# An encoder block on eight cores: first feed-forward in three parts, weights in a ring of eight places

## The chip, the cores and the metric

The kernel runs on all 8 cores of one Trainium2 chip. Each core computes the output of its own 64 of the 512 positions; what every core needs of all positions (the first feed-forward, k and v) it computes itself. There is no traffic between cores. The metric is the device time in microseconds of the slowest core; smaller is better. The engines are TensorE (PE; its weight loads stand as PEld), VectorE (DVE), ScalarE (ACT), GpSimd (POOL) and SyncE (SP), which issues nearly every DMA.

## What is computed

All in float32, with x of 512 positions by 1024 features, d_ff = 2816 and a memory of 256 rows:

```
h = x + 0.5 * (silu(rms(x) @ w1_gate) * (rms(x) @ w1_up)) @ w1_down
n = rms(h); q | k | v | f | gate_f | gate_a = split(n @ w_in)
y = (sigmoid(gate_f) * (fourier(f) @ w_fb) + sigmoid(gate_a) * (attention(q, k, v) @ w_ab)) @ w_out
h = h + y
h = h + cross_attention(rms(h), rms(mem))
h = h + 0.5 * (silu(rms(h) @ w2_gate) * (rms(h) @ w2_up)) @ w2_down
out = rms(h) * g_final
```

q and k get a per-head RMS norm and a rotation by position tables (rope_cos, rope_sin), which are loaded from memory.

## The kernel before, in words

**The stream.** All weights lie in one array `stream` of chunks of up to 1 MiB (128 partitions x 2048 columns), in the order in which TensorE uses them. SP issues one DMA for each chunk, in that order and on one queue (`load`, line 399). A chunk goes to a landing place `raw[b]`; the place is given out by `places` (line 133) as a ring: `SLOT[c]` is the place of chunk c and `BEFORE[c]` the chunk that had it last. SP waits until TensorE has used `BEFORE[c]` (`chunk_used`), or, for a place that served something else until then, for the semaphore in `SLOT_FREE`. Since SP goes by the order, a chunk that must wait holds up all behind it. RING = 6 places exist from the start, 48 KiB of each partition; further places open after the first feed-forward, where its operands were (21 places in all).

**First feed-forward, k and v: the split stage.** These products have two operands split into a high part and a low part in the type fp32r. ACT makes the high part of a chunk (`hi_through`, line 481; four places `w_hi`), DVE subtracts and leaves the low part where the raw chunk was (`lo_through`, line 804). `product` (line 356) then issues three matmuls (hi x hi, hi x lo, lo x hi) of 128x128 by 512 positions. A pair j of chunks gate_up1_j gives two tiles of 128 hidden features: PE does `project` for the gate (ps_a) and for up (ps_b), 48 matmuls each; DVE scales the gate, ACT takes Silu, DVE scales up and multiplies (`product` semaphore), ACT makes the high part `ff_hi`, DVE the low part `ff_lo`.

The 11 pairs are done in two halves, of 6 and 5 pairs. After each half comes its down-projection: for each of 4 pairs p of output tiles, two chunks (down1_half_p, 6 or 5 tiles of hidden features each); PE accumulates over both chunks in ps_c or ps_d, and DVE adds half of it to `h` (line 914). Before the first chunk PE waits for the `ff_lo` that it needs alone, so it covers the last pair's steps on DVE and ACT. In the second half ACT and DVE also make, for each finished tile of `h`, the operands of the next norm (`high`, `square`, `low`, `add_squares`). Then PE does `project_new` for k (chunk 38), tile by tile.

**After that.** Products for the core's own positions take the raw chunk as it landed (`piece`, line 1298: 16 matmul instructions for a chunk of 1 MiB). The order on PE after k is: turn h tiles 0 and 1 (`turn_features`, four transposes each, into `h_turned`), unit q0 with the turning of the norm factors between its two chunks, q1, v in eight steps (`v_feature`), the other turns, positions, then gates, attention and branches, `w_out`, cross-attention, and the second feed-forward: 22 chunks of ffn2 and 13 of down2. The final norm and the store follow.

**Tables.** rope_cos and rope_sin (256 KB each) are issued by ACT on its own DMA queue, after the first pair's gate chunk of the second half, since that half has only 10 tiles of `ff_hi` and leaves F + 20 to F + 24 free. `mem` (1 MiB) is issued by SP in the stream, behind chunk `MEM_WITH`.

**Memory.** F is the region of `ff_hi` and `ff_lo`, 24 KiB each. Later it holds kq, head_a, partner, rope, v_rows and, in F + 32 to F + 48, `h_turned`. `h` lies in 0 to 16 KiB, `k_both` and `q_hi` follow in its place.

Of the kernel before, what the change touches and what calls it, by code (L numbers as in the profile page):

```python
# [25 lines left out]
P = 128  # L26
CORES = 8
TOKENS = 512
# [20 lines left out]
HALF_PAIRS = (range(0, 6), range(6, FF_PAIRS))  # L49
HALF_SPLIT = (6, 5)  # L50
# [15 lines left out]
for _h in range(2):  # L66
    for _j in HALF_PAIRS[_h]:
        _chunks(f"gate_up1_{_j}", (D_TILES, COLS), (D_TILES, COLS))
    for _p in range(DOWN_PAIRS):
        _chunks(f"down1_{_h}_{_p}", (HALF_SPLIT[_h], COLS), (HALF_SPLIT[_h], COLS))  # L70
# [59 lines left out]
RING = 6  # L130


def places(count, extra):
# [3 lines left out]
    for c in range(N_CHUNKS):  # L137
        free[0:0] = [(count + i, None) for i in range(extra.get(c, 0))]
        count += extra.get(c, 0)
        b, last = free.pop(0)  # L140
        slot.append(b)
        before.append(last)
        free.append((b, c))
# [4 lines left out]
SLOT, BEFORE = places(RING, {FIRST["gf0"]: 3, FIRST["gf0"] + 3: 1, FIRST["yf0"] - 1: 3, FIRST["ya0"] + 1: 1, FIRST["ya1"]: 1,  # L148
# [10 lines left out]
def encoder_block(nc, xT, memT, stream, gains, head_gains, rope, channel_dft, position_dft, identity,  # L159
                  final_gain, out_tokens):  # L160
    with ExitStack() as ctx:
# [5 lines left out]
        def sem(name):  # L167
# [37 lines left out]
        ff_hi = at("ff_hi", [P, 12, TOKENS], F, F32R)  # L205
        ff_lo = at("ff_lo", [P, 12, TOKENS], F + 24, F32R)
# [11 lines left out]
        k_both = at("k_both", [P, 2, 2, TOKENS], 4, F32R)  # L218
        q_hi = at("q_hi", [P, D_TILES, 2, OWN], 0, F32R)
# [38 lines left out]
        raw_kib = [*(16 + 8 * b for b in range(RING)), F + 24, hi_kib[2], hi_kib[3], hi_kib[0], X, X + 8, X + 16,  # L258
                   hi_kib[1], F + 8, F + 32, 0, 8, F, F + 16, F + 40]
# [24 lines left out]
        def turned_bank(u):  # L284
# [49 lines left out]
            ("chunk_used", FIRST["k"]), ("chunk_used", HI_LAST[2] + 1), ("chunk_used", HI_LAST[3] + 1),  # L334
            ("chunk_used", FIRST["k"] + 1), ("v_features", 1),
            ("v_features", 2), ("v_features", 3), V_USED, ("q_lo", 2), ("zt_full", 2),
            ("scores", N_HEADS // 2), ("scores", N_HEADS // 2), ("pv", N_KV), ("pv", N_KV),
            ("chunk_used", FIRST["cv"] + 1))))

        MEM_WITH = SLOT.index(15)  # L340
# [89 lines left out]
        def _(pool):  # L430
# [10 lines left out]
            pool.wait_ge(S["h_new"], 2 * D_TILES)  # L441
# [36 lines left out]
        def _(act):  # L478
# [55 lines left out]
            for half in range(2):  # L534
                if half == 1:
                    act.wait_ge(S["chunk_used"], FIRST[f"gate_up1_{HALF_PAIRS[1][0]}"])
                    act.dma_start(rope_cos[:, :], rope[0]).then_inc(S["rope_loaded"], 16)
                    act.dma_start(rope_sin[:, :], rope[1]).then_inc(S["rope_loaded"], 16)
                for j in HALF_PAIRS[half]:
# [6 lines left out]
                    two = slice(2 * (j - HALF_PAIRS[half][0]), 2 * (j - HALF_PAIRS[half][0]) + 2)  # L546
                    copy(ff_hi[:, two, :], up_t[:, :, :]).then_inc(S["ff_hi"], 1)
                for p in range(DOWN_PAIRS):
                    hi_through(FIRST[f"down1_{half}_{p}"] + 3)
                    if half == 1:  # L550
                        if p == DOWN_PAIRS - 1:
                            hi_through(FIRST["k"] + 2)
                        for d in (2 * p, 2 * p + 1):
                            high(d, G_MIX, (S["h_new"], D_TILES + d + 1))
                            square(d, 1, (S["h_new"], D_TILES + d + 1))
            hi_through(FIRST["v"])


            act.preload_act_table(ACT.Abs_reciprocal_sqrt)
# [46 lines left out]
            turned_high(0)  # L606
            turned_high(1)
# [23 lines left out]
            act.wait_ge(S["h_turned"], 2)  # L631
# [5 lines left out]
            act.wait_ge(S["h_turned"], 6)  # L637
# [157 lines left out]
        def _(dve):  # L795
# [77 lines left out]
            for half in range(2):  # L873
                for j in HALF_PAIRS[half]:
# [11 lines left out]
                    lo_through(c + 3)  # L886
# [12 lines left out]
                    two = slice(2 * (j - HALF_PAIRS[half][0]), 2 * (j - HALF_PAIRS[half][0]) + 2)  # L899
# [832 lines left out]
```

## Time and profile before

| | |
|---|---|
| median of 3 runs | 577.79 us (576.76 to 578.07) |
| the profiled execution | 576.98 us |
| its span on the slowest core (core 1) | 575.2 us |
| spans of the eight cores | 570.8 to 575.2 us |
| PE, DVE, ACT busy | 555.3, 230.1, 172.4 us |
| stream bytes | 104.41 MB on the queue of SP |

The span runs from the first to the last instruction of a core; the time also holds the start and the end around it, 1.78 us here. PE is busy for 97% of the span. The DMA row of the slices shows two regimes: up to about 371 us the stream comes at a third of the rate or less, from there to 568 us it runs without a gap.

### The profile page before, as it was taken

To read this page: it belongs to the slowest core of one execution; us is meant where nothing else is said; L and a number is where in the kernel's file an instruction comes from. 1 tells how busy PE (TensorE), PEld (TensorE's weight loads), DVE (VectorE), ACT (ScalarE), POOL (GpSimd) and SP (SyncE) were. 2 spreads that over 40 slices of the span, in tenths; PEclk is the share of its full clock that TensorE was granted. 3 is DMA by queue.
4 is the path that set the end of the run, shared out by engine and by line. 5 is a ranking of instruction groups with operands and counts; after the bars stand their busy time and mean duration, and the time that the engine had idled before them with its cause. 6 is when DMAs were issued, how large, how long until landed. Compare 5 with 4: busy or idle time off the path is not lost.

```text
span 575.2 us, 7137 instructions; the slowest of 8 cores (570.8 to 575.2 us)
## 1 busy us (share of the span) xinstructions
PE 555.3 (97%) x3073; PEld 432.8 (75%) x3073; DVE 230.1 (40%) x279; ACT 172.4 (30%) x222; POOL 19.5 (3%) x29
## 2 busy tenths in 40 slices
PE   4999999999999999999999999999999999899976
PEld 3878888888888888888888888877875667656643
DVE  4576543542432322542641555567732132311101
ACT  4554311311322111321311333344753601400100
POOL 0000000000000000000000000100007110000000
PEclk9999999999999999999999999999999999999997
DMA  8972321211233242421211243499999999999993
GB/s 206 290 268 89 132 74 60 105 55 59 106 129 134 95 173 74 145 75 46 92 46 47 91 129 152 172 317 335 339 304 325 250 329 335 337 340 335 312 318 139
DMA packets 18175, 105.80 MB, mean 184 GB/s; under 512 B 2272, under 2 KB 2784, under 8 KB 7904
## 3 DMA queue, kind: packets, MB, share of 16 engines
q1 hardware_dynamic: 17424, 104.41, 55.2%
q10 hardware_dynamic: 720, 0.94, 0.5%
q8 instruction: 24, 0.39, 0.3%
q14 instruction: 7, 0.06, 0.0%
HBM read 105.08 MB, written 0.26 MB: 183 GB/s over the span
## 4 chain that ended last, share of the span: by engine, by line
PE 87%; DMA 9%; DVE 1%; SPq 1%; ACT 1%; issue 0%; DVEq 0%; ACTq 0%
PE ps_b L1298 13%; PE ps_a L359 7%; PE ps_a L358 7%; PE ps_a L360 7%; DMA raw<-stream 6%; PE ps_b L359 6%; PE ps_b L358 6%; PE ps_b L360 6%; PE ps_c L358 4%; PE ps_c L359 4%; PE ps_d L359 4%; PE ps_c L360 4%; PE ps_d L360 4%; PE ps_d L358 4%; DMA h<-xT 3%; PE ps_a L1420 1%
## 5 line engine op out<-in xcount | busy, mean ns | idle before, releaser
L494 ACT ACTIVATE w_hi<-raw 128x2048 fp32r<-128x2048 f32 (+3 forms) x46 | 68.5, 1497 | 65.9 <-PE ps_d L360 33.5
L799 DVE TENSOR_TENSOR w_lo<-raw,w_hi 128x2048 fp32r<-128x2048 f32 (+3 forms) x46 | 81.2, 1774 | 15.6 <-ACT w_hi L494 15.6
L358 PE MATMUL ps_a<-x_parts,w_hi 128*128 128x512 f32 x176 | 69.5, 395 | 7.9 <-DVE x_parts L816 7.9
L360 PE MATMUL ps_a<-x_parts,w_lo 128*128 128x512 f32 x176 | 69.0, 392 | 0.0
L359 PE MATMUL ps_a<-x_parts,w_hi 128*128 128x512 f32 x176 | 69.0, 392 | 0.0
L358 PE MATMUL ps_b<-x_parts,w_hi 128*128 128x512 f32 x160 | 62.7, 392 | 0.0
L359 PE MATMUL ps_b<-x_parts,w_hi 128*128 128x512 f32 x160 | 62.7, 392 | 0.0
L360 PE MATMUL ps_b<-x_parts,w_lo 128*128 128x512 f32 x160 | 62.6, 391 | 0.0
L1298 PE MATMUL ps_b<-raw,scaled 128*64 128x256 f32 (+1 forms) x448 | 49.9, 375 | 0.0
L358 PEld LDWEIGHTS ps_a<-x_parts,w_hi 128*128 128x128 f32 x176 | 33.4, 190 | 15.1 <-issue 8.1
L1298 PEld LDWEIGHTS ps_b<-raw,scaled 128*64 128x64 f32 x448 | 30.6, 137 | 15.1 <-issue 2.1
L799 DVE TENSOR_TENSOR up_t<-ps_b,row_factor 128x1024 f32<-128x1024 f32 x10 | 12.2, 1223 | 68.4 <-PE ps_b L360 68.4
L494 ACT ACTIVATE ff_hi<-up_t 128x1024 fp32r<-128x1024 f32 x11 | 11.7, 1063 | 91.8 <-DVE up_t L799 91.8
L359 PEld LDWEIGHTS ps_a<-x_parts,w_hi 128*128 128x128 f32 x176 | 33.3, 189 | 7.1 <-issue 0.2
L360 PEld LDWEIGHTS ps_a<-x_parts,w_lo 128*128 128x128 f32 x176 | 33.3, 189 | 7.0
L358 PEld LDWEIGHTS ps_b<-x_parts,w_hi 128*128 128x128 f32 x160 | 30.3, 189 | 6.4
L360 PEld LDWEIGHTS ps_b<-x_parts,w_lo 128*128 128x128 f32 x160 | 30.3, 189 | 6.3
L359 PEld LDWEIGHTS ps_b<-x_parts,w_hi 128*128 128x128 f32 x160 | 30.3, 189 | 6.3
L358 PE MATMUL ps_c<-ff_hi,w_hi 128*128 128x512 f32 x88 | 34.2, 389 | 0.0
L359 PE MATMUL ps_c<-ff_lo,w_hi 128*128 128x512 f32 x88 | 34.2, 389 | 0.0
L360 PE MATMUL ps_c<-ff_hi,w_lo 128*128 128x512 f32 x88 | 34.2, 389 | 0.0
L358 PE MATMUL ps_d<-ff_hi,w_hi 128*128 128x512 f32 x88 | 34.2, 389 | 0.0
(229 smaller groups left out, 751.1 us busy)
## 6 DMA issues: line engine op xcount, KB each, us to landing
raw<-stream SPq DMA_DIRECT2D x79, 1024.0 KB, 13.1
raw<-stream SPq DMA_DIRECT2D x8, 768.0 KB, 4.2
raw<-stream SPq DMA_DIRECT2D x8, 640.0 KB, 3.8
raw<-stream SPq DMA_DIRECT2D x8, 512.0 KB, 22.5
raw<-stream SPq DMA_DIRECT2D x8, 256.0 KB, 9.1
h<-xT SPq DMA_DIRECT2D x4, 512.0 KB, 9.8
mem<-memT SPq DMA_DIRECT2D x1, 1024.0 KB, 13.0
dft<-position_dft SPq DMA_DIRECT2D x1, 256.0 KB, 18.9
```

Source lines behind the costliest of these rows:

```text
L358: nc.tensor.matmul(out, a[0], b[0], start=start, stop=False)
L359: nc.tensor.matmul(out, a[0], b[1], start=False, stop=False)
L360: return nc.tensor.matmul(out, a[1], b[0], start=False, stop=stop)
L494: return nc.scalar.activation(out, in_, ACT.Copy, scale=scale)
L799: return nc.vector.tensor_tensor(out, a, b, op)
L1298: last = nc.tensor.matmul(unit_bank(u)[rows, :], stack[:, k, :], raw[SLOT[c]][:, first:first + cols], start=k == 0, stop=k == k_tiles - 1)
L1420: last = nc.tensor.matmul(zt_bank[:, d * P:(d + 1) * P], h_turned[:, 4 * half + d, k, :], dft[:, k, :], start=k == 0, stop=k == TOKEN_TILE ...
```

## The change

The three parts have 4, 4 and 3 pairs of gate and up chunks. The down-projection of a part has one chunk for a pair of output tiles, with all 8 (or 6) tiles of hidden features in it; PE begins it with the tiles that were ready before the last pair (LATE = 2 tiles come after). `ff` holds both halves of the split for 8 tiles at most, 32 KiB instead of 48, and its last 16 KiB become landing places 6 and 7 of the ring (F + 32, F + 40), until `h_turned` takes them over: in chunks from k on these two are not given out again. The stream has 101 chunks instead of 105 with the same bytes. With this:

- k is chunk 34; q0, q1 follow in 35 to 38, v in 39, gf0 in 40 and 41. Chunks 40 and 41 follow down chunks 32 and 33 in places 0 and 1; before, gf0 needed places that opened after the last down chunk.
- the rope tables are issued by ACT after the last down chunk (and after the high part of v), since `ff` now covers their place until then;
- `turn_features(0)` and `(1)` move on PE from before q0 to after the fourth step of v, and the copies `turned_high(0)` and `(1)` on ACT to before `q_high`;
- `h` is added to three times (24 instead of 16 additions), and `h_new` counts to 24;
- `k_both` moves to 0 and `q_hi` to F + 12, and the late places of the ring are opened by other events.

```diff
--- before
+++ after
@@ -46,8 +46,10 @@
-HALF_PAIRS = (range(0, 6), range(6, FF_PAIRS))
-HALF_SPLIT = (6, 5)
+PARTS = (range(0, 4), range(4, 8), range(8, FF_PAIRS))
+PART_TILES = tuple(2 * len(pairs) for pairs in PARTS)
+LAST = len(PARTS) - 1
+LATE = 2
...
@@ -63,11 +65,11 @@
-for _h in range(2):
-    for _j in HALF_PAIRS[_h]:
+for _h in range(len(PARTS)):
+    for _j in PARTS[_h]:
         _chunks(f"gate_up1_{_j}", (D_TILES, COLS), (D_TILES, COLS))
     for _p in range(DOWN_PAIRS):
-        _chunks(f"down1_{_h}_{_p}", (HALF_SPLIT[_h], COLS), (HALF_SPLIT[_h], COLS))
+        _chunks(f"down1_{_h}_{_p}", (PART_TILES[_h], COLS))
...
@@ -127,7 +129,8 @@
-RING = 6
+RING = 8
+TURNED_PLACES = 6, 7
...
@@ -140,12 +143,13 @@
-        free.append((b, c))
+        if not (c >= FIRST["k"] and b in TURNED_PLACES):
+            free.append((b, c))
     return slot, before
-SLOT, BEFORE = places(RING, {FIRST["gf0"]: 3, FIRST["gf0"] + 3: 1, FIRST["yf0"] - 1: 3, FIRST["ya0"] + 1: 1, FIRST["ya1"]: 1,
+SLOT, BEFORE = places(RING, {FIRST["gf1"]: 3, FIRST["f1"]: 1, FIRST["yf0"]: 3, FIRST["ya0"] + 1: 1, FIRST["ya1"]: 1,
...
@@ -202,8 +206,7 @@
-        ff_hi = at("ff_hi", [P, 12, TOKENS], F, F32R)
-        ff_lo = at("ff_lo", [P, 12, TOKENS], F + 24, F32R)
+        ff = at("ff", [P, max(PART_TILES), 2, TOKENS], F, F32R)
...
@@ -215,8 +218,8 @@
-        k_both = at("k_both", [P, 2, 2, TOKENS], 4, F32R)
-        q_hi = at("q_hi", [P, D_TILES, 2, OWN], 0, F32R)
+        k_both = at("k_both", [P, 2, 2, TOKENS], 0, F32R)
+        q_hi = at("q_hi", [P, D_TILES, 2, OWN], F + 12, F32R)
...
@@ -255,8 +258,8 @@
-        raw_kib = [*(16 + 8 * b for b in range(RING)), F + 24, hi_kib[2], hi_kib[3], hi_kib[0], X, X + 8, X + 16,
-                   hi_kib[1], F + 8, F + 32, 0, 8, F, F + 16, F + 40]
+        raw_kib = [*(16 + 8 * b for b in range(6)), F + 32, F + 40, F + 24, hi_kib[2], hi_kib[3], hi_kib[0], X, X + 8,
+                   X + 16, hi_kib[1], 8, F + 32, 0, F + 8, F, F + 16, F + 40]
...
@@ -331,13 +334,12 @@
-            ("chunk_used", FIRST["k"]), ("chunk_used", HI_LAST[2] + 1), ("chunk_used", HI_LAST[3] + 1),
-            ("chunk_used", FIRST["k"] + 1), ("v_features", 1),
-            ("v_features", 2), ("v_features", 3), V_USED, ("q_lo", 2), ("zt_full", 2),
-            ("scores", N_HEADS // 2), ("scores", N_HEADS // 2), ("pv", N_KV), ("pv", N_KV),
-            ("chunk_used", FIRST["cv"] + 1))))
-        MEM_WITH = SLOT.index(15)
+            ("chunk_used", FIRST[f"gate_up1_{PARTS[LAST][0]}"]), ("chunk_used", HI_LAST[2] + 1),
+            ("chunk_used", HI_LAST[3] + 1), ("chunk_used", FIRST["k"] + 1), ("v_features", 1), ("v_features", 2),
+            ("v_features", 3), V_USED, ("h_turned", D_TILES), ("zt_full", 2), ("scores", N_HEADS // 2),
+            ("scores", N_HEADS // 2), ("pv", N_KV), ("pv", N_KV), ("chunk_used", FIRST["cv"] + 1))))
+        MEM_WITH = SLOT.index(17)
...
@@ -438,7 +440,7 @@
-            pool.wait_ge(S["h_new"], 2 * D_TILES)
+            pool.wait_ge(S["h_new"], len(PARTS) * D_TILES)
...
@@ -531,31 +533,30 @@
-            for half in range(2):
-                if half == 1:
-                    act.wait_ge(S["chunk_used"], FIRST[f"gate_up1_{HALF_PAIRS[1][0]}"])
-                    act.dma_start(rope_cos[:, :], rope[0]).then_inc(S["rope_loaded"], 16)
-                    act.dma_start(rope_sin[:, :], rope[1]).then_inc(S["rope_loaded"], 16)
-                for j in HALF_PAIRS[half]:
+            for part, pairs in enumerate(PARTS):
+                for j in pairs:
                     c = FIRST[f"gate_up1_{j}"]
                     hi_through(c + 2)
                     act.wait_ge(S["gate_out"], j + 1)
                     nc.scalar.activation(silu_t[:, :, :], gate_t[:, :, :], ACT.Silu).then_inc(S["silu"], 1)
                     hi_through(c + 3)
                     act.wait_ge(S["product"], j + 1)
-                    two = slice(2 * (j - HALF_PAIRS[half][0]), 2 * (j - HALF_PAIRS[half][0]) + 2)
-                    copy(ff_hi[:, two, :], up_t[:, :, :]).then_inc(S["ff_hi"], 1)
+                    two = slice(2 * (j - pairs[0]), 2 * (j - pairs[0]) + 2)
+                    copy(ff[:, two, 0, :], up_t[:, :, :]).then_inc(S["ff_hi"], 1)
                 for p in range(DOWN_PAIRS):
-                    hi_through(FIRST[f"down1_{half}_{p}"] + 3)
-                    if half == 1:
+                    hi_through(FIRST[f"down1_{part}_{p}"] + 2)
+                    if part == LAST:
                         if p == DOWN_PAIRS - 1:
                             hi_through(FIRST["k"] + 2)
                         for d in (2 * p, 2 * p + 1):
-                            high(d, G_MIX, (S["h_new"], D_TILES + d + 1))
-                            square(d, 1, (S["h_new"], D_TILES + d + 1))
+                            high(d, G_MIX, (S["h_new"], LAST * D_TILES + d + 1))
+                            square(d, 1, (S["h_new"], LAST * D_TILES + d + 1))
             hi_through(FIRST["v"])
+            act.wait_ge(S["chunk_used"], FIRST["k"])
+            act.dma_start(rope_cos[:, :], rope[0]).then_inc(S["rope_loaded"], 16)
+            act.dma_start(rope_sin[:, :], rope[1]).then_inc(S["rope_loaded"], 16)
...
@@ -603,8 +604,6 @@
-            turned_high(0)
-            turned_high(1)
...
@@ -628,13 +627,14 @@
-            act.wait_ge(S["h_turned"], 2)
+            turned_high(0)
+            turned_high(1)
             q_high(q_source, q_hi, (S["roped"], 2), S["q_hi"])
             turned_high(2)
             turned_high(3)
             v_out(0)
             turned_high(4)
-            act.wait_ge(S["h_turned"], 6)
+            act.wait_ge(S["h_turned"], 4)
...
@@ -883,7 +883,8 @@
-                    lo_through(c + 3)
+                    if j != pairs[-1]:
+                        lo_through(c + 3)
...
@@ -896,28 +897,28 @@
-                    two = slice(2 * (j - HALF_PAIRS[half][0]), 2 * (j - HALF_PAIRS[half][0]) + 2)
-                    minus(ff_lo[:, two, :], up_t[:, :, :], ff_hi[:, two, :]).then_inc(S["ff_lo"], 1)
-                if half == 1:
+                    two = slice(2 * (j - pairs[0]), 2 * (j - pairs[0]) + 2)
+                    minus(ff[:, two, 1, :], up_t[:, :, :], ff[:, two, 0, :]).then_inc(S["ff_lo"], 1)
+                if part == LAST:
                     clear(1)
                 for p in range(DOWN_PAIRS):
-                    c = FIRST[f"down1_{half}_{p}"]
-                    lo_through(c + 2)
+                    c = FIRST[f"down1_{part}_{p}"]
+                    lo_through(c + 1)
                     for m in range(2):
                         d = 2 * p + m
                         if m == 0:
-                            dve.wait_ge(S["down_tile"], DOWN_PAIRS * half + p + 1)
+                            dve.wait_ge(S["down_tile"], DOWN_PAIRS * part + p + 1)
                         else:
-                            dve.wait_ge(S["chunk_used"], c + 2)
-                        if half == 1:
-                            dve.wait_ge(S["h_new"], d + 1)
+                            dve.wait_ge(S["chunk_used"], c + 1)
+                        if part > 0:
+                            dve.wait_ge(S["h_new"], D_TILES * (part - 1) + d + 1)
                         nc.vector.scalar_tensor_tensor(h[:, d, :], (ps_c, ps_d)[p % 2][:, m, :], 0.5, h[:, d, :],
                                                        ALU.mult, ALU.add).then_inc(S["h_new"], 1)
-                    if half == 1:
+                    if part == LAST:
                         for m in range(2):
                             low(2 * p + m, 1, G_MIX)
                             add_squares(2 * p + m, 1)
-                    lo_through(c + 3)
+                    lo_through(c + 2)
...
@@ -1254,26 +1255,29 @@
-                if half == 0:
+                if part == 0:
                     pe.wait_ge(S["up_out"], 2)
+                def down(p, k_ranges):
+                    c, out = FIRST[f"down1_{part}_{p}"], (ps_c, ps_d)[p % 2]
+                    for pairs_ready, k_range in k_ranges:
+                        pe.wait_ge(S["ff_lo"], pairs_ready)
+                        for m in range(2):
+                            for k in k_range:
+                                last = product(out[:, m, :], weight(c, k, m), (ff[:, k, 0, :], ff[:, k, 1, :]),
+                                               k == 0, k == tiles - 1)
+                            if m == 0 and k == tiles - 1:
+                                last.then_inc(S["down_tile"], 1)
+                    last.then_inc(S["chunk_used"], 1)
                 for p in range(DOWN_PAIRS):
-                    out = (ps_c, ps_d)[p % 2]
-                    split = HALF_SPLIT[half]
-                    if D_TILES * half + 2 * p >= 4:
-                        pe.wait_ge(S["h_new"], D_TILES * half + 2 * p - 2)
-                    for i in range(2):
-                        c = FIRST[f"down1_{half}_{p}"] + i
-                        pe.wait_ge(*lo_ready(c))
-                        pe.wait_ge(S["ff_lo"], first_pair + -(-(split * (i + 1)) // 2))
-                        for m in range(2):
-                            for k in range(split):
-                                kt = split * i + k
-                                last = product(out[:, m, :], weight(c, k, m), (ff_hi[:, kt, :], ff_lo[:, kt, :]),
-                                               kt == 0, kt == 2 * split - 1)
-                            if i == 1 and m == 0:
-                                last.then_inc(S["down_tile"], 1)
-                        last.then_inc(S["chunk_used"], 1)
+                    if DOWN_PAIRS * part + p >= 2:
+                        pe.wait_ge(S["h_new"], D_TILES * part + 2 * p - 2)
+                    pe.wait_ge(*lo_ready(FIRST[f"down1_{part}_{p}"]))
+                    if p == 0:
+                        down(p, [(pairs[-1], range(tiles - LATE)), (pairs[-1] + 1, range(tiles - LATE, tiles))])
+                    else:
+                        down(p, [(pairs[-1] + 1, range(tiles))])
...
@@ -1341,10 +1345,8 @@
-            pe.wait_ge(S["h_new"], 2 * D_TILES)
-            turn_features(0)
+            pe.wait_ge(S["h_new"], len(PARTS) * D_TILES)
             pe.wait_ge(S["up_out"], FF_PAIRS)
-            turn_features(1)
...
@@ -1381,11 +1383,9 @@
-            pe.wait_ge(S["h_turned_act"], 2)
             piece(U["q1"], 0)
             head_stat(0)
             piece(U["q1"], 1)
-            pe.wait_ge(S["h_turned_act"], 1)
...
@@ -1396,6 +1396,10 @@
+            pe.wait_ge(S["taken"], 2)
+            turn_features(0)
+            pe.wait_ge(S["unit_out"], 2)
+            turn_features(1)
```

## Rows read from the trace of the kernel before

**Rows 1.** The page's 40 slices of 14.4 us, clock and DMA.
```profile
PEclk9999999999999999999999999999999999999997
DMA  8972321211233242421211243499999999999993
```
**Rows 2.** Waits of PE, core 1: us in total, times, longest.
```profile
PE ps_b L1298 <- DMA raw<-stream: 4.8, 3, 2.1
```
**Rows 3.** The chain that ended last, in order: start, us, what.
```profile
382.66 0.44 PE ps_d L1333 x4
...
526.51 34.99 DMA raw<-stream
```
**Rows 4.** Timeline of PE in down2: start, us, instructions, idle before them.
```profile
544.81 7.99 PE L1298 MATMUL ps_b<-raw,ff_own 128*64 128x256 f32 x72
...
561.54 7.96 PE L1298 MATMUL ps_b<-raw,ff_own 128*64 128x256 f32 x56 [2.07 <-DMA raw<-stream]
```
**Rows 5.** Busy time by stretch: PE, PEld, DVE, ACT, POOL, clock, DMA share, GB/s.
```profile
371.00:384.00 13.00, 13.00 (x64) 10.28 (x64) 7.53 (x10) 5.95 (x7) 2.50 (x2) 1.00 0.94 298
...
561.50:566.00 4.50, 4.46 (x26) 2.47 (x28) 0.00 (x0) 0.00 (x0) 0.00 (x0) 0.62 0.84 320
```
**Rows 6.** DMA of 371 to 568 us.
```profile
DMA packets 9230, 62.34 MB, mean 316 GB/s; under 512 B 1024, under 2 KB 1024, under 8 KB 2176
```
**Rows 7.** SP's issue of chunks 43 (v) and 66 (cq): start, us.
```profile
370.90 0.33 SPq L406 DMA_DIRECT2D raw<-stream  x1
...
442.54 0.33 SPq L406 DMA_DIRECT2D raw<-stream  x1
```
**Rows 8.** DMA issues: chunks 43, 66 and 104 (the last): KB, us to landing.
```profile
raw<-stream SPq DMA_DIRECT2D x1, 1024.0 KB, 4.8
...
raw<-stream SPq DMA_DIRECT2D x1, 1024.0 KB, 9.7
...
raw<-stream SPq DMA_DIRECT2D x1, 512.0 KB, 30.2
```
**Rows 9.** Timeline of DVE and ACT, last pair of the second half.
```profile
305.62 1.22 DVE L799 TENSOR_TENSOR gate_t<-ps_a,row_factor 128x1024 f32<-128x1024 f32 x1 [4.99 <-PE ps_a L360]
316.50 1.22 DVE L799 TENSOR_TENSOR up_t<-ps_b,row_factor 128x1024 f32<-128x1024 f32 x1 [8.26 <-PE ps_b L360]
320.38 1.22 DVE L799 TENSOR_TENSOR ff_lo<-up_t,ff_hi 128x1024 fp32r<-128x1024 f32 x1
...
319.09 1.06 ACT L494 ACTIVATE ff_hi<-up_t 128x1024 fp32r<-128x1024 f32 x1 [9.99 <-DVE up_t L799]
```
**Rows 10.** Timeline of DVE and ACT ahead of k.
```profile
366.11 2.29 DVE L799 TENSOR_TENSOR w_lo<-raw,w_hi 128x2048 fp32r<-128x2048 f32 x1 [4.19 <-ACT w_hi L494]
...
369.04 0.72 ACT L494 ACTIVATE x_parts<-h,gain 128x512 fp32r<-128x512 f32 x1 [2.96 <-DVE h L914]
```
**Rows 11.** Timeline behind k, PE and DVE.
```profile
385.93 3.67 PE L1298 MATMUL ps_b<-raw,x_own 128*64 128x256 f32 x32
...
387.26 0.16 DVE L993 COPY token_factor<-ps_c 128x4 f32<-128x4 f32 x1
...
388.69 1.28 DVE L942 SCALAR_TENSOR_TENSOR partner<-partner,head_gain,rope_sin 128x1024 f32<-128x1024 f32 x1
...
393.80 0.42 DVE L970 COPY kq<-ps_d 128x256 f32<-128x256 f32 x1 [1.37 <-PE ps_d L1321]
...
396.47 0.38 PE L1321 MATMUL ps_d<-ident,unit_sb 128*128 128x128 f32 x2
```
**Rows 12.** DMA issues of the page: two tables on ACT's queue.
```profile
rope_sin<-rope ACTq DMA_DIRECT2D x1, 256.0 KB, 5.8
final_gain_sb<-final_gain ACTq DMA_DIRECT2D x1, 256.0 KB, 10.3
```
**Rows 13.** Core 4: its span and clock; what its PE waited for.
```profile
core 4: 571.9 us, clock 0.997
...
PE ps_b L1298 <- DMA raw<-stream: 0.9, 1, 0.9
```

More of the change, by code:

```diff
@@ L870, in _ @@
             norm_factor(0)
-            for half in range(2):
-                for j in HALF_PAIRS[half]:
+            for part, pairs in enumerate(PARTS):
+                for j in pairs:
                     c = FIRST[f"gate_up1_{j}"]
@@ L1242, in _ @@
             pe.wait_ge(S["consts_set"], 4)
-            for half in range(2):
-                first_pair = HALF_PAIRS[half][0]
-                for j in HALF_PAIRS[half]:
+            for part, pairs in enumerate(PARTS):
+                tiles = PART_TILES[part]
+                for j in pairs:
                     c = FIRST[f"gate_up1_{j}"]
@@ L1655, in weight_stream @@
     row = 0
-    for half in range(2):
-        chunks += gate_up(a["w1_gate"][0], a["w1_up"][0], HALF_PAIRS[half])
-        rows = 2 * HALF_SPLIT[half] * P
-        chunks += column_chunks(a["w1_down"][0][row:row + rows], COLS, [HALF_SPLIT[half]] * 2)
+    for pairs, tiles in zip(PARTS, PART_TILES):
+        chunks += gate_up(a["w1_gate"][0], a["w1_up"][0], pairs)
+        rows = tiles * P
+        chunks += column_chunks(a["w1_down"][0][row:row + rows], COLS)
         row += rows
```

## The prediction

> **What bounds the kernel now.** I read the slices of the page first. The clock of PE is full in all but the last slice, and the DMA row shows two regimes: idle most of the time up to about 371 us, then full to the end [rows 1]. The chain in order of time says how the second ends: its last long piece is 34.99 us of one weight transfer, so the end is set by the stream, not by PE [rows 3]. The waits of PE put a size on it: it stands 4.8 us for the stream, in three places, all in the last unit [rows 2]. The timeline shows what else this costs. Behind the last of these waits 56 matmul instructions take 7.96 us, where 72 of the same kind took 7.99 us shortly before, 0.111 us each; 56 at that pace are 6.2 us, so 1.75 us are lost [rows 4]. In that stretch the granted clock was 0.62 on average, some of it at the lower of the two levels, 1.2 instead of 2.4 GHz, after the idle pieces; between 371 and 384 us, with PE never idle, it was 1.00 [rows 5]. So what the late stream costs core 1 is 4.8 + 1.75 = 6.6 us.
>
> From 371 to 568 us 62.34 MB move at a mean of 316 GB/s, 3.32 us for each 1 MiB chunk [rows 6], and the last chunk lands 30.2 us after its issue, all of it queue [rows 8]. Landing later than planned is therefore decided by how many bytes are left when this stretch begins, and by any gap in it.
>
> **The stream after the change.** The order of SP makes the count exact. Before, v (chunk 43) is issued at 370.90, when the last down chunk but for its release is done [rows 7], and lands 4.8 us later [rows 8]; gf0 and all behind it come after. After the change v follows down chunk 31 and gf0's first chunk follows 32, which end 16.3 and 8.2 us before the last one, at a time when the DMA engines stand idle; both have landed by 371 us. That is 2 MiB less in the full stretch. The rope tables go the other way: 2 x 256 KB, hidden so far in the idle regime, are now issued behind the last down chunk and add 0.5 MiB. Net 1.5 MiB, at 3.32 us each: **5.0 us earlier** for every chunk behind.
>
> A stream that runs ahead can hit its own gates. Places come free by what PE does, and PE is no earlier. The nearest gate in this stretch is chunk cq: it takes the place of the first ga0 chunk, before and after, is issued at 442.54 and lands 9.7 us later, at 452.2 [rows 7, 8]. With nothing queued ahead of it a chunk takes 4.8 us to land (that of v). So cq can come at most 9.7 - 4.8 = 4.9 us earlier, less what PE is later by (0.6, below): **4.3 us** of the 5.0 are kept. The gates of ya1, now `h_turned` at 8, and of ck0, `zt_full` at 2, lie within about a microsecond of it, and I cost them at no more. Behind cq the queue is long and no gate bites.
>
> **PE up to k.** The matmuls are the same in number: 22 tiles of hidden features by 8 output tiles by 3. They stream at 10.88 us for 48 (from the gate's to the up chunk's release, 305.62 and 316.50 [rows 9]), 0.2267 us each. What could add time is the third edge between a part and its down-projection, where PE must be fed while the last pair goes through DVE, ACT and DVE. In the trace that chain runs from 316.50 to 321.60 (`ff_lo` starts at 320.38, takes 1.22), ff_hi on ACT ending at 320.15 [rows 9]; one low copy that stood in it is removed. It needs 5.1 us, some 4.9 without that copy. PE covers it with the early tiles: 6 x 2 x 3 = 36 matmuls, 8.2 us, in the first two parts, and 4 x 2 x 3 = 24, 5.44 us, in the last. So nothing is lost, with 0.3 to 0.5 us to spare in the last part. If that cover is gone it costs at most the difference to 1 us.
>
> A second narrow place is ahead of k. Its high copy now waits for down chunk 32, is put on ACT ahead of two `high` and two `square`, and its low copy on DVE comes behind what these feed. From the release of chunk 32 I add: ACT 1.9 for the high copy, then 0.72 for `high` [rows 10], then DVE low, add, low, add at about 0.7 each, 2.7 in all, then 2.29 for the low copy of k [rows 10]. That is 7.6 us, against 36 x 0.2267 = 8.16 us of the last down chunk. Nothing is lost, 0.3 to 0.5 us to spare; a miss costs some tenths. The eight added updates of h on DVE lie in parts where it is idle for half the time: nothing.
>
> **PE behind k.** The turns of two tiles, 0.44 us each [rows 3], are done later: no work added. But q0 now starts 0.87 us sooner, and its second chunk (half of the 3.67 us from 385.93) would end at 386.9 instead of 387.8, while `token_factor`, for which q1 waits, is written at 387.42 [rows 11]. PE now stands 0.57 us there. On this I count **+0.6 us** of PE. The waits added ahead of the moved turns, `taken` and `unit_out` at 2, are those whose results `head_stat(1)` has needed just before.
>
> **The rope tables.** DVE reads them at 388.69, and has 1.37 us of idle time ahead of `take(0)`, done at 394.22, which PE wants only at 396.47 [rows 11]: 3.6 us of slack, so they must land by 392.3. They are issued at about 375.5, behind the high copy of v. In the idle regime one lands in 5.8 us; the nearest transfer of the same size and queue in the full regime, final_gain, takes 10.3 [rows 12]. From 5.8 to 10.3 for the first, and for the second up to 4.5 more, that is 381.3 to 390.3. I take the late end, since the engines are full, and it is still in time. Final_gain also shows that ACT's queue doesn't stand behind SP's: chunks issued at about that time landed after 30 us [rows 8]. The Trainium skill says so in "DMA: Bandwidth & Descriptors", section "Issuing engines are not separate DMA queues": DMAs of different engines run on the same 16 DMA engines and interleave. By that rule the tables take bandwidth from the stream, and they don't wait for its backlog; by a single queue they would land behind it, which is a rival below. The trace agrees with the rule, by final_gain's 10.3 us against the 30.2 of a chunk.
>
> **The sum.** Core 1: 575.2 - 6.6 + 0.6 = 569.2 if PE never waits. With the stream 4.3 us earlier, its last unit meets chunks landing at about the time PE asks for them, and some 0.5 us of waiting remain: 569.7. The slowest core is then another. Core 4 has a span of 571.9, of which only 0.9 us are waits for the stream [rows 13]: 571.9 - 0.9 + 0.6 = 571.6. The kernel becomes bound by PE on the core that started latest. With the 1.78 us around the span of the profiled execution (576.98 - 575.2) this is **573.4 us**, against 576.98, and 577.79 for the median of the runs. I give 573.5: what varies from run to run at the end of the stream no longer counts, so I take little of the 0.8 us between the profile and the median.
>
> **The rivals.**
>
> A. *The lead is partly lost.* Several gates, each with a delay of a microsecond, leave 2 us of the lead. For: cq's gate is 4.9 us off, others little more. Against: the stream lost nothing at these gates so far. Core 1 then has 575.2 - 2 - 0.5 of clock: a time of 574.5 to 575.5.
>
> B. *The narrow places are missed.* 0.5 us at the last edge and 0.5 at k, and the 0.6 of q1 on top; PE is the bound, so it adds to the sum: 574.4 to 575.
>
> C. *No change.* If the lead is swallowed (the stretch's rate falls by as much, since 5 us in 196 are 2.5% of 316 GB/s), the end stays: 576.5 to 578. Against: nothing in the change touches the rate.
>
> D. *Slower: the rope tables come too late.* One mechanism: they land behind the chunks that were queued ahead of them and those issued up to 390 us, at about 400 us. DVE's rotation would be 11 us late, less 3.6 of slack: PE stands 7.7 us ahead of combine(q1), k and q are late for the scores, and the places behind v open later by as much. The time is 573.4 + 7.7 = 581. It decides the sign if they land later than 392.3 + 3.6 = 396. For: the regime is full when they are issued. Against: final_gain's 10.3 us.
>
> **How the numbers follow.** The forecast has 0.58, A 0.13, B 0.10, C 0.10, D 0.09. About 0.2%, 1.2 us, is what a measurement of this kernel can tell from no change. Forecast, A and B are faster, 0.81; of C 0.08 are no change and 0.02 slower, D is slower. I give 0.79, 0.11 and 0.10, since A may end near the bound. The range: the lower end is core 1's sum without any wait and a run in which no core starts late, 569.2 + 1.8 = 571.0, and 571.2 leaves little below it; the upper takes in A and B and about half of C, 577.3.
>
> **What would show it.** PE's waits for the stream fall from 4.8 us to under 1 on every core, and the clock stays full behind 555 us. SP issues v at about 354 us and the next two at 363 and 371; cq lands near 448; the last chunk near 563.4. One new wait of PE on `token_factor`, 0.5 to 0.6 us. The rope tables land between 381 and 390. Wrong would be: a wait of PE on `ff_lo` or w_lo near 338 or 371 us, one ahead of q1's turning, or a stretch behind 371 us with a rate under 310 GB/s.

## The result

| | before | after |
|---|---|---|
| median of 20 runs | 577.81 us | 576.62 us |
| ratio, 95% interval | | 0.9973 (0.9962 to 0.9983) |
| profiled execution | 576.98 us | 577.27 us |
| spans of the eight cores | 570.8 to 575.2 us | 568.5 to 575.4 us |

The change makes the kernel faster by 0.27%, 1.6 us. The forecast was 573.5 us, 4.3 us under the median before, so the sign is right and the size is not: little more than a third of the expected gain is there. The profiled execution of after is one of its slower ones, so sizes are taken from the ratio, and from the traces only what they show inside. (In some executions a die gets a lower clock for a while; the two medians of this table hold them, and differ by 1.2 us, the ratio and all ratios and medians below leave them out.)

The page's slices of after, clock and DMA, look as before [rows 1]:

```profile
PEclk9999999999999999999999999999999999999997
DMA  8994322322412322321312324399999999999992
```

The waits of PE, cores 4 (the slowest), 7 and 6 of after (us in total, times, longest):

```profile
PE ps_b L1302 <- DMA raw<-stream: 2.6, 2, 1.9
PE ps_b L1302 <- DVE token_factor L994: 0.5, 1, 0.5
...
PE ps_b L1302 <- DMA raw<-stream: 3.4, 3, 1.5
...
PE ps_b L1302 <- DMA raw<-stream: 0.2, 1, 0.2
```

The wait for the stream that was to vanish [rows 2] is gone on some cores and not on others: 2.6, 2.6 and 3.4 us on cores 2, 4 and 7, 0.8 and 1.1 on cores 0 and 3, 0.2 on core 6, none on cores 1 and 5. The small new wait on `token_factor` is there as forecast. The end of core 4, timeline of PE and busy time by stretch, is like that of core 1 before [rows 4, 5]:

```profile
546.14 9.88 PE L1302 MATMUL ps_b<-raw,ff_own 128*64 128x256 f32 x88
557.96 2.40 PE L1302 MATMUL ps_b<-raw,ff_own 128*64 128x256 f32 x16 [1.94 <-DMA raw<-stream]
561.07 8.75 PE L1302 MATMUL ps_b<-raw,ff_own 128*64 128x256 f32 x56 [0.70 <-DMA raw<-stream]
...
555.00:561.00 6.00, 3.42 (x26) 1.62 (x22) 0.85 (x2) 0.51 (x2) 0.00 (x0) 0.86 1.00 334
561.00:566.00 5.00, 4.93 (x24) 2.85 (x26) 0.00 (x0) 0.00 (x0) 0.00 (x0) 0.50 0.70 270
```

Two idle pieces, then 56 instructions in 8.75 us, with 0.50 of the clock granted over 5 us, the lower level; the 0.86 of the stretch ahead of it says that the clock had fallen before 561 us. PE waits less than core 1 did, 2.6 instead of 4.8 us, and loses more in clock, 2.5 instead of 1.75 us. This loss doesn't follow from every wait: core 7 stands 3.4 us in three pieces, none over 1.5 us, keeps a mean clock of 0.999, and ends at 573.8.

**Where the gain went.** The first half of the mechanism is all there. SP's issues of v (at 355.25) and gf0 (363.41), then cq (443.87, core 4), and what each took to land; behind them cq on cores 1 and 7:

```profile
355.25 0.33 SPq L408 DMA_DIRECT2D raw<-stream  x1
363.41 0.33 SPq L408 DMA_DIRECT2D raw<-stream  x1
443.87 0.33 SPq L408 DMA_DIRECT2D raw<-stream  x1
...
raw<-stream SPq DMA_DIRECT2D x1, 1024.0 KB, 4.7
raw<-stream SPq DMA_DIRECT2D x1, 1024.0 KB, 4.9
raw<-stream SPq DMA_DIRECT2D x1, 1024.0 KB, 6.7
...
raw<-stream SPq DMA_DIRECT2D x1, 1024.0 KB, 6.3
raw<-stream SPq DMA_DIRECT2D x1, 1024.0 KB, 8.8
```

Before, cq took 9.7 us from its issue to its landing on core 1 [rows 7, 8], and 9.7 us in the mean of the eight cores, most of it in the queue. Now it takes 6.3 to 8.8 us, 7.6 in the mean, and it is issued 0.9 us later (444.2 instead of 443.3 us in the mean). So it lands only 1.2 us earlier, at 451.8 instead of 453.0 us, and the last chunk of the stream 0.9 us earlier, at 564.9 instead of 565.8 us. The count of bytes says it for the whole stream. These are the DMA totals from 371 us to the end and from 455 us to the end, before (core 1) and after (core 4):

```profile
DMA packets 9519, 62.61 MB, mean 307 GB/s; under 512 B 1056, under 2 KB 1312, under 8 KB 2464
DMA packets 5711, 36.07 MB, mean 300 GB/s; under 512 B 640, under 2 KB 896, under 8 KB 1734
```
```profile
DMA packets 9519, 61.04 MB, mean 299 GB/s; under 512 B 1056, under 2 KB 1312, under 8 KB 2720
DMA packets 5653, 35.84 MB, mean 298 GB/s; under 512 B 637, under 2 KB 893, under 8 KB 1677
```

At 371 us the stream is 1.57 MB ahead, exactly the 1.5 MiB of the count. At 455 us it is 0.23 MB ahead on these two, and over the eight cores the mean left is 36.12 MB before and 36.00 after: 0.12 MB. The 5.0 us of lead have shrunk to 0.4. Of the 1.46 MB that are lost, 0.34 go between 371 and 420 us (a mean of 313 GB/s before, 306 after) and 1.12 between 420 and 455 us. Busy time of that stretch (the last two columns are DMA share and GB/s), core 0 and core 7, before:

```profile
420.00:455.00 35.00, 34.75 (x266) 22.66 (x266) 9.41 (x21) 16.26 (x35) 13.54 (x16) 1.00 1.01 331
...
420.00:455.00 35.00, 34.75 (x264) 22.11 (x263) 10.23 (x22) 16.64 (x36) 13.54 (x16) 1.00 0.99 305
```

and after:

```profile
420.00:455.00 35.00, 34.75 (x263) 23.18 (x262) 10.39 (x24) 17.36 (x38) 13.54 (x16) 1.00 0.91 298
...
420.00:455.00 35.00, 34.75 (x267) 22.64 (x266) 9.49 (x21) 16.38 (x35) 13.56 (x16) 1.00 0.98 284
```

The mean over all eight cores is 319 GB/s before and 287 after. 32 GB/s for 35 us are 1.1 MB, 3.5 us of the stream. My reading is that the lead is not used, because landing places come free too late in this stretch: SP may issue no chunk ahead of its place, so a stream that is ahead has less in flight, and moves less. (The share in which the DMA engines are busy falls by less than the rate, from 1.00 to 0.97 in the mean, so for the most part they are not idle but move less while busy; why is not shown.) That is the theory that the experiments test (G). Its rivals: the stream is bound by its bytes and the rest is a matter of which core gets the bandwidth (R), and PE is the bound (P).

### The profile page after: what moved, and what is told of

Same layout as the page of the kernel before. It is cut to its first block, busy times and chain, and to the rows that moved or that the text cites. A ratio compares the mean times of both kernels' runs of the same rounds, so it can differ in the third digit from the quotient of the medians.

```text
span 575.4 us, 7131 instructions; the slowest of 8 cores (568.5 to 575.4 us)
## 1 busy us (share of the span) xinstructions
PE 556.2 (97%) x3073; PEld 433.1 (75%) x3073; DVE 235.4 (41%) x283; ACT 171.7 (30%) x218; POOL 19.6 (3%) x29
## 4 chain that ended last, share of the span: by engine, by line
PE 85%; DMA 9%; DVE 2%; SPq 1%; ACT 1%; issue 1%; DVEq 0%; ACTq 0%
PE ps_b L1302 12%; PE ps_a L361 6%; PE ps_a L362 6%; PE ps_a L360 6%; DMA raw<-stream 6%; PE ps_b L361 6%; PE ps_b L360 6%; PE ps_b L362 6%; PE ps_c L360 4%; PE ps_c L361 4%; PE ps_d L361 4%; PE ps_c L362 4%; PE ps_d L360 4%; PE ps_d L362 4%; DMA h<-xT 3%; PE ps_a L1424 1%
## 5 line engine op out<-in xcount | busy, mean ns | idle before, releaser
L799 DVE TENSOR_TENSOR w_lo<-raw,w_hi 128x2048 fp32r<-128x2048 f32 (+2 forms) x42 | 81.0, 1928 | 12.9 <-ACT w_hi L496 12.9
L496 ACT ACTIVATE w_hi<-raw 128x2048 fp32r<-128x2048 f32 (+2 forms) x42 | 68.0, 1622 | 59.1 <-PE ps_c L362 31.5
L541 ACT ACTIVATE silu_t<-gate_t 128x1024 f32<-128x1024 f32 x11 | 11.7, 1062 | 92.1 <-DVE gate_t L799 92.1
L496 ACT ACTIVATE ff<-up_t 128x1024 fp32r<-128x1024 f32 x11 | 11.7, 1062 | 91.1 <-DVE up_t L799 91.1
L360 PE MATMUL ps_c<-ff,w_hi 128*128 128x512 f32 x88 | 34.2, 389 | 0.0
L361 PE MATMUL ps_c<-ff,w_hi 128*128 128x512 f32 x88 | 34.2, 389 | 0.0
L362 PE MATMUL ps_c<-ff,w_lo 128*128 128x512 f32 x88 | 34.2, 389 | 0.0
```

The lines of the kernel that those rows point to most:

```text
L360: nc.tensor.matmul(out, a[0], b[0], start=start, stop=False)
L361: nc.tensor.matmul(out, a[0], b[1], start=False, stop=False)
L362: return nc.tensor.matmul(out, a[1], b[0], start=False, stop=stop)
L496: return nc.scalar.activation(out, in_, ACT.Copy, scale=scale)
L541: nc.scalar.activation(silu_t[:, :, :], gate_t[:, :, :], ACT.Silu).then_inc(S["silu"], 1)
L799: return nc.vector.tensor_tensor(out, a, b, op)
```

## The experiments

Every ratio is to the kernel before, from runs on the same chip. Different submissions ran on different chips, whose times for the kernel before differ by some 3 us, so kernels are compared within one group.

### First group: four single edits of the changed kernel

**Half places.** ck0, ck1, co0 and co1 are 512 KB, half a place each. ck1 goes to the second half of ck0's place and co1 to that of co0's; the place saved is passed on.

```diff
+SECOND_HALF = {FIRST["ck1"]: FIRST["ck0"], FIRST["co1"]: FIRST["co0"]}
+HALF_PLACE = {c: 23 + i for i, c in enumerate(SECOND_HALF)}
...
+        if c in SECOND_HALF:
+            host = slot[SECOND_HALF[c]]
+            free = [f for f in free if f[0] != host] + [(host, c)]
+            slot.append(HALF_PLACE[c])
+            before.append(None)
+            continue
...
-                             FIRST["ck0"]: 1, FIRST["cv"]: 2, FIRST["ffn2_1"]: 2, FIRST["ffn2_8"] + 1: 1})
+                             FIRST["ck0"]: 1, FIRST["co0"]: 2, FIRST["ffn2_2"]: 2, FIRST["ffn2_8"] + 1: 1})
```

> The changed kernel, but ck1 shares a landing place with ck0 and co1 with co0 (each is half a place), so that cq takes the place that f1 leaves instead of the one that ga0 leaves, some 4 us sooner. Theory G (the stream's lead at 371 us is real, and is spent between 415 and 455 us because places come free too late): cq is issued at 439 instead of 443-444, the stream's rate between 420 and 455 us rises from about 290 GB/s towards 310, the last chunk lands 1 to 2 us earlier as the mean of the cores, and the time falls by 1 to 1.5 us against the changed kernel, to 575.1 to 575.6. Theory R (the lead survives, but the slowest of eight cores is set by how the bandwidth falls to the cores in the run): no change, 576.6. Theory P (PE is the bound on the core that started latest): no change, 576.6.

Measured: ratio 0.9973 (0.9962 to 0.9985), median 573.13 us where the kernel before had 574.73. cq is issued at 440.3 on the mean of the cores and lands at 449.5, the stretch of 420 to 455 us moves at 305 GB/s, and the last chunk lands at 561.0. One core still waits for the stream, 0.4 us. So the stream does what G says, but the time doesn't show it: the changed kernel was not in this group, and in its three comparisons it had 0.9973, 0.9981 and 0.9983, from which this edit alone gains 0 to 0.6 us, where G expected 1 to 1.5. The later groups test it only together with the next edit.

**Token factor first.**

```diff
-            lo_through(FIRST["v"])
             dve.wait_ge(S["rf_turned"], 1)
...
                 nc.vector.tensor_copy(token_factor[:, 0:TOKEN_TILES], turned_rf[:, :, 0]).then_inc(S["token_factor_out"], 1)
+            lo_through(FIRST["v"])
```

> The changed kernel, but DVE writes own_factor and token_factor ahead of the low copy of v instead of behind it. PE's new wait of 0.5 us on token_factor goes. Theory G: all that PE releases comes 0.5 us earlier, and so does the stream behind the gates: time 576.1. Theory P: the same 0.5 us. Theory R: 0 to 0.3 us.

Measured: 0.9977 (0.9965 to 0.9988). The wait of PE on `token_factor` is gone on every core; what it is worth by itself is below what the group tells, also by the three ratios of the changed kernel.

**Holding gf0.** One line in `load`, ahead of the first gf0 chunk:

```diff
+                if c == FIRST["gf0"]:
+                    sp.wait_ge(S["chunk_used"], FIRST["k"])
```

> The changed kernel, but SP waits for the last down chunk before it issues the first chunk of gf0, so that one of the two MiB of lead is given back (3.3 us of the stream). Theory G: the lead was lost anyway by 455 us, so the end moves by at most 0.5 us: 576.6 to 577.1. Theory R or a stream bound by its bytes from 371 us on: the whole 3.3 us come back, 579 to 580.

Measured: 1.0000 (0.9983 to 1.0016), 574.13 us. That is not the 3.3 us of the held chunk, but seems more than G allowed: 1.0 to 1.6 us over the changed kernel's three ratios. It had no control beside it, and the third group repeats it with one.

**No rope tables.**

```diff
-            act.wait_ge(S["chunk_used"], FIRST["k"])
-            act.dma_start(rope_cos[:, :], rope[0]).then_inc(S["rope_loaded"], 16)
-            act.dma_start(rope_sin[:, :], rope[1]).then_inc(S["rope_loaded"], 16)
...
+            pool.wait_ge(S["chunk_used"], FIRST["k"])
+            nc.gpsimd.memset(rope_cos[:, :], 1.0).then_inc(S["rope_loaded"], 16)
+            nc.gpsimd.memset(rope_sin[:, :], 0.0).then_inc(S["rope_loaded"], 16)
```

> The changed kernel, but the two rope tables are not loaded; GpSimd writes constants in their place, so the rotation is left out of the result. 0.5 MiB less in the dense stretch, 1.6 us of the stream. Theory G: the extra lead is lost at the same gates, at most 0.4 us: 576.2 to 576.6. Theory R or bound by bytes: 1.6 us, 575.0.

Measured: 0.9977 (0.9964 to 0.9991). The changed kernel had 0.9973, 0.9981 and 0.9983 in its three comparisons; 1.6 us would have put this run near 0.995. Taking 0.5 MiB out of the dense stretch brings nothing that can be seen, as G says.

### Second group: controls and both edits together

> The changed kernel as it is, to stand beside the others on one chip. Expected of both theories: ratio to the kernel before 0.9975 to 0.9985; its trace shows the DMA share under 0.95 between 420 and 455 us and PE waits for the stream of 0.5 to 3 us on half of the cores.

Measured: 0.9981 (0.9968 to 0.9994). The stretch of 420 to 455 us has 289 GB/s as the mean of the cores, and five cores wait between 1.3 and 3.8 us for the stream, one 1.1, two not at all.

> The changed kernel with both edits: the two half chunks share places, and DVE writes token_factor ahead of the low copy of v. Theory G with P behind it (once the lead is kept, no core waits for the stream and PE alone sets the end): the gains add up, 0.5 us of PE's wait on top of the first edit alone, ratio to before 0.9962 to 0.9966. Rival, the stream still sets the end of the slowest core: no more than the first edit alone, 0.9973.

Measured: 0.9951 (0.9936 to 0.9966), 573.56 us beside 575.60 for the changed kernel: 2.0 us. The interval lies wholly under that of the control. Three cores wait for the stream, 0.3 to 1.4 us, where the control had six with 1.1 to 3.8 us; the last chunk lands at 561.5 us in the mean of the cores instead of 565.1. The 2.0 us belong to both edits together; how they divide is not shown.

> As the run with both edits, and without loading the rope tables (GpSimd writes constants in their place; the rotation is left out of the result). Another 1.6 us of lead for the stream. PE-bound theory: no more than 0.2 us, the same ratio as with both edits. Rival, bound by the stream's bytes: 1.6 us less.

Measured: 0.9953 (0.9935 to 0.9971), the same as with the tables. That is the number of the PE-bound theory, but the trace doesn't bear it out. The slowest core, core 5 with 573.3 us, stands 2.0 us for the stream:

```profile
PE ps_b L1319 <- DMA raw<-stream: 2.0, 2, 1.5
```

Cores 1, 2 and 6 wait 2.1, 2.4 and 0.9 us. The stream is 0.52 MB further at 371 us than with the tables (60.52 and 61.04 MB left), level with it at 420 us (45.90 and 45.88), and its last chunk lands later, at 563.0 instead of 561.5 us. So this run had no more lead to use: what the tables left free was gone by 420 us. It says nothing on whether PE would bound a stream that is further ahead.

> The kernel before, with ck1 in the place of ck0 and co1 in that of co0. Theory G says that the stream there has no lead to lose, its gates were open in time, so a place more is worth nothing: ratio 0.9995 to 1.0005. If places were short in themselves it would gain as the changed kernel did, 0.998 or less.

Measured: 1.0003 (0.9988 to 1.0018). Here the same edit brought cq's issue forward from 443.3 to 439.8 us (means), but not its landing, which is at 453.8 (453.0 before), and nothing to the end. The stretch moves at 319 GB/s in the mean with it, as without: a place more is worth nothing to a stream that has no lead.

### Third group: the lead held back, with the gates as they are and with them open

> The changed kernel, control for the three runs beside it on this chip; ratio to before 0.9973 to 0.9981 as so far.

> The changed kernel with the first chunk of gf0 held until the last down chunk is used, beside its own control this time. The first hold gave a ratio of 1.0, which is more than the 0.5 us that theory G allowed and less than the 3.3 us of the held chunk. Revised G: the changed kernel keeps 0.2 to 0.3 MB of lead behind the gates on average, and the hold takes that: 1 us or a little more, ratio 0.9993 to 1.0. Bound by bytes: 3.3 us, ratio 1.003.

> The kernel with both edits again (shared half places, token_factor first), control for the last run: ratio 0.995 to 0.996.

> Both edits, and gf0's first chunk held. With the gates of cq and co1 open, a MiB of lead given away at 371 us should now be missing at the end: theory G expects PE waits for the stream of 2 us and more to come back and 2 to 3 us lost against the same kernel without the hold, ratio 0.999 to 1.0. Rival (the places pay by themselves, whatever the lead): less than 1 us lost, ratio up to 0.997.

| kernel | ratio to before | median, us | MB left at 371 | MB left at 455 | GB/s 420 to 455 | last chunk lands, us |
|---|---|---|---|---|---|---|
| changed | 0.9983 (0.9972 to 0.9993) | 573.70 | 61.04 | 35.77 | 288 | 562.9 |
| changed, held | 0.9987 (0.9972 to 1.0002) | 573.66 | 62.09 | 35.73 | 309 | 562.7 |
| both edits | 0.9962 (0.9948 to 0.9977) | 572.98 | 61.03 | 34.66 | 313 | 559.2 |
| both edits, held | 0.9974 (0.9959 to 0.9989) | 573.38 | 62.09 | 35.06 | 325 | 561.1 |

The median of the kernel before is 574.63 us in this group. The columns behind it are means of the eight cores, worked out from one row for each core, and for the last column from the landing of the last chunk of weights on each core. The rows of 420 to 455 us for core 0 and core 7, changed kernel:

```profile
420.00:455.00 35.00, 34.75 (x266) 22.67 (x265) 9.38 (x20) 16.22 (x36) 13.55 (x16) 1.00 0.96 283
...
420.00:455.00 35.00, 34.75 (x260) 22.87 (x259) 9.83 (x23) 17.09 (x38) 13.55 (x16) 1.00 0.95 293
```

changed kernel with gf0 held:

```profile
420.00:455.00 35.00, 34.75 (x261) 22.84 (x261) 9.71 (x22) 16.88 (x38) 13.54 (x16) 1.00 0.93 319
...
420.00:455.00 35.00, 34.75 (x265) 22.26 (x265) 9.98 (x22) 16.23 (x37) 13.54 (x16) 1.00 1.00 293
```

both edits:

```profile
420.00:455.00 35.00, 34.75 (x264) 22.26 (x265) 10.02 (x22) 16.19 (x37) 13.55 (x16) 1.00 0.99 327
...
420.00:455.00 35.00, 34.75 (x267) 22.66 (x266) 9.38 (x20) 16.25 (x37) 13.55 (x16) 1.00 0.99 307
```

PE's busy time is 34.75 us in all of them; the rate differs. For the stream this settles G. In the changed kernel 1.05 MB were taken from the lead at 371 us, and at 455 us nothing is missing (35.77 and 35.73 MB left), nor at the end (562.9 and 562.7 us): the gates would have eaten it. With the gates open the same hold leaves 0.4 MB missing at 455 us, and the last chunk lands 1.9 us later. A stream bound by its bytes is excluded: it would have lost 3.3 us in both. Opening the places lets the last chunk land 3.7 us earlier (3.6 in the second group).

For the time the evidence is weaker. Both edits gain 0.7 us here against the control, by the medians, with intervals that overlap; the clear gain is that of the second group. My revised expectation for the held kernel, a microsecond and more, is not borne out: 0.0 us here. Why the first group had 1.0000 is open, since it had no control and the interval is wide; at most 0.5 us, G's own first number, fits this group, which doesn't measure that finely.

The last run is a miss of mine too: I expected 2 to 3 us and a ratio of 0.999 to 1.0, and it lost 0.4 us by the medians, less than the group tells from none. The number is that of the rival, that the places pay by themselves, and this run doesn't exclude it. Against it stands the kernel before, where the same places paid nothing. My reading is that a part of the lead is spare, as PE sets the end on nearly all cores: six cores don't wait for the stream with the hold, seven without. The waits of PE with both edits, core 0, and core 6, its slowest:

```profile
PE ps_a L377 <- DVE x_parts L833: 8.0, 1, 8.0
PE ps_d L1628 <- DVE c_pt L1163: 0.8, 1, 0.8
...
PE ps_b L1319 <- DMA raw<-stream: 1.6, 1, 1.6
```

The first two rows are core 0's. It has no wait for the stream at all, nor have six others; on core 0 cq is now issued at 438.85 us, where the changed kernel of this group issued it at 443.74; core 6 has 1.6 us and a span of 571.3, the others 566.7 to 569.7.

## Why the prediction was wrong

- **The bound.** Right: before, the end was set by the stream, and on core 1 by the clock that fell after the idle pieces.
- **The count of bytes.** Right: 1.57 MB less at 371 us, v and gf0 issued at 355.25 and 363.41, landing in 4.7 and 4.9 us (core 4) in the idle regime.
- **What the gates leave.** This is the step that failed. I took cq as the one gate near enough, gave it the 4.8 us that v needed with nothing ahead of it, and kept 4.3 of the 5.0 us; ya1 and ck0 were costed at a microsecond at most. Two things were mis-sized. The 4.8 us came from a chunk issued when most DMA engines stood idle, with nothing queued ahead of it. Cq took 7.6 us in the mean, because the engines were full and the chunk ahead of it, released by a gate of its own, was still 0.8 to 3.3 us from landing. In the terms of the sum: 9.7 - 7.6 - 0.9 = 1.2 us kept at cq, where I had 9.7 - 4.8 - 0.6 = 4.3; on core 7 cq lands later than before in spite of the lead. And I looked for the one gate at which the lead would end, where what counts is the places that all of them free together: from 420 to 455 us the stream runs at 287 instead of 319 GB/s, and the kernels with the places opened move 309 and 313 there, where their controls have 289 and 288. What is kept at 455 us is 0.1 to 0.4 MB over three executions of the changed kernel, 0.4 to 1.1 us. My rival A had the mechanism, and with 2 us left still too much of it.
- **The slowest core.** A second term of the sum. I took core 4's span less its own waits, 0.9 us [rows 13], for the floor of all, since it had started late. In the profile of after the same core waits 2.6 us for the stream, loses 2.5 us in clock and ends at 575.4. Which cores wait changes from one execution to the next, and goes with the rate that each one gets: from 455 to 540 us cores 2, 3, 4 and 7 of after moved 325 to 330 GB/s and waited 1.1 us and more, the others 332 to 338 and waited 0.8 us at most. The floor itself was not too low: 575.4 less 2.6 and 2.5 is 570.3, where the sum had 571.6. The sum even held a wait twice: core 4 stood for `token_factor` before the change already, so of the 0.6 us only 0.1 was new there. Its waits before:

```profile
PE ps_b L1298 <- DVE token_factor L993: 0.5, 1, 0.5
```

  That PE alone sets the end is seen only with both edits, and there on seven cores of eight.
- **PE up to k.** Right: no wait on `ff_lo` at any edge, and none ahead of k. The high copy and the low copy of k, timelines of ACT and DVE, core 4:

```profile
363.48 1.92 ACT L496 ACTIVATE w_hi<-raw 128x2048 fp32r<-128x2048 f32 x1 [6.25 <-PE ps_c L362]
...
368.57 2.28 DVE L799 TENSOR_TENSOR w_lo<-raw,w_hi 128x2048 fp32r<-128x2048 f32 x1
```

  7.4 us from the start of the one to the end of the other, 7.6 forecast.
- **PE behind k.** Right: 0.5 us on `token_factor`, 0.57 forecast.
- **The rope tables.** The size was right, the issue was not behind the high copy of v but at 372.5, between two ACTIVATEs. They land after 5.1 and 9.4 us and DVE reads them at 389.40, 7 us after the second. The first one is in ahead of the 381 us that I gave. DMA issues and the reading DVE instruction:

```profile
rope_cos<-rope ACTq DMA_DIRECT2D x1, 256.0 KB, 5.1
rope_sin<-rope ACTq DMA_DIRECT2D x1, 256.0 KB, 9.4
...
389.40 1.29 DVE L943 SCALAR_TENSOR_TENSOR partner<-partner,head_gain,rope_sin 128x1024 f32<-128x1024 f32 x1
```

  So rival D is out, and the rule of the Trainium skill ("DMA: Bandwidth & Descriptors", "Issuing engines are not separate DMA queues") agrees with the trace once more: the first table lands at 377.6 us, while a chunk that SP had issued before it, at 371.9, lands at 382.0.
- **The rivals.** B and D did not happen. C had the time, 576.5 to 578, and the mechanism: the rate did fall, by 10% from 420 to 455 us and by 2% in the 49 us before. What I held against it, that nothing in the change touches the rate, was wrong, since a stream that is ahead of its gates slows down. One of my signs of being wrong came with it: a rate under 310 GB/s behind 371 us (298 up to 455 us, where it had been 315).

## What to carry to other kernels

A stream that starts ahead keeps its lead only if the places come free ahead too. Before pricing a prefetch, take the landing minus the issue of every gated transfer in the stretch behind it, not of the nearest one, and subtract what such a transfer takes there with the engines full and the one ahead of it still on its way; the small remainders are what the lead may be. (This is drawn from one kernel, and no other one tests it.) Two half-size transfers that each hold a whole place are worth a look then: sharing places, with the 0.5 us wait on `token_factor` taken away, gave 2.0 us of 575.6 in one group, where the whole change had given 1.3, and 0.7 us in the other; without a lead, sharing gave nothing. And the slowest core of one profile need not be that of the next, so a floor needs the waits of all of them.

## What the runs showed of the hardware

A chunk of 1 MiB that found nothing ahead of it and the engines mostly idle (v in after) landed 4.7 to 6.0 us after its issue on the eight cores. Cq, of the same size, took 6.3 to 8.8 us when all cores kept the engines full and the chunk ahead of it was still 0.8 to 3.3 us from landing. From 455 to 540 us of after the cores moved 325 to 338 GB/s each, and those at the lower end were the ones whose PE waited. On core 4 PE's granted clock was 0.86 over 555 to 561 us, with an idle piece of 1.94 us in it, and 0.50 over 561 to 566 us; between 371 and 384 us on core 1 before, with no piece idle, it was 1.00. Its 56 instructions took 8.75 us instead of 6.2. On core 7, with three idle pieces of 1.5 us at most, the mean clock of the span stayed at 0.999.
